# Two filler units carried in PSUM from the projection stage into the recurrence stage

### What is the reference?

```python
h = rmsnorm(x, g_pre)
s5_x, s5_z, rw_p, rw_z, pl_x, pl_z, gate_cols = jnp.split(h @ w_in, IN_SPLITS, axis=-1)
y_s5, ... = s5_mix(s5_x, ...)
y_rw, ... = rwkv_mix(rw_p, ...)
y_pl, ... = pool_mix(pl_x, ...)
u_s5 = (y_s5 * jax.nn.silu(s5_z)) @ w_up_s5
u_rw = (y_rw * jax.nn.silu(rw_z)) @ w_up_rwkv
u_pl = (y_pl * jax.nn.silu(pl_z)) @ w_up_pool
gates = jax.nn.sigmoid(gate_cols.astype(jnp.float32)).reshape(bt, t, N_BRANCH, D_MODEL)
merged = gates[:, :, 0] * u_s5 + gates[:, :, 1] * u_rw + gates[:, :, 2] * u_pl
out = merged.astype(x.dtype) @ w_o
return x + rmsnorm(out, g_post), ...
```

### Which lines change?

After the last unit of the projection stage, TensorE multiplies the first two filler units (384 columns each, 48 matmuls) into two PSUM banks that are now shared by both stages, and leaves them there. The recurrence stage counts them as done (eight pieces). The pieces that TensorE itself issues ahead of the first tile stay 24; each prompt tile's last segment, after its `ON` transposes, gets five pieces in place of six, so unit ends no longer fall on the same pieces of each tile.

```diff
+CARRIED = 2
...
+                def carried(u):
+                    n, (at, w), q = len(blocks), CH[u], (units + u) % R
+                    if u == 0:
+                        pe.wait_ge(lo_done, n + 1)
+                    pe.wait_ge(ev_done, units + u - 2)
+                    for k in range(KT):
+                        split_mm(pe, ps[q][:, 0:w], whi[n % R][:, k], wlo[n % R][:, k], e.h_hi[:, k, at:at + w], e.h_lo[:, k, at:at + w],
+                                 k == 0, k == KT - 1)
...
+                for u in range(CARRIED):
+                    carried(u)
...
-          "ON": 42, "end": 48}
+          "ON": 42, "end": 47}
...
-HEAD = {"lora": 12, "ssq": 20, "end": 24}
+HEAD = {"lora": 20, "ssq": 28, "end": 32}
...
-        fps = [ctx.enter_context(nc.psum_tensor(f"f_ps{i}", [P, 512], F32)) for i in range(2)]
+        fps = e.fps
...
-                issued = [0]
+                pe.sem_inc(f_mm, CARRIED)
+                issued = [CARRIED * PIECES]
...
+            e.fps = [fctx.enter_context(nc.psum_tensor(f"f_ps{i}", [P, 512], F32)) for i in range(2)]
...
-                e.proj_ps = [pctx.enter_context(nc.psum_tensor(f"proj_ps{i}", [P, 512], F32)) for i in range(RW)]
+                e.proj_ps = e.fps + [pctx.enter_context(nc.psum_tensor("proj_ps", [P, 512], F32))]
```

### What did one profiled run look like?

One profiled execution on the slowest core, in us unless ns is written; L12 is line 12 of the kernel. 1 busy time (PEld: TensorE's weight loads), 2 busy tenths in 40 slices (PEclk: granted clock), 3 DMA queues, 4 the chain that ended last, 5 costly groups with the idle time before them and its releaser, 6 DMA issues. The chain is left out here.

```text
span 1425.5 us, 32230 instructions
## 1 busy us (share of the span) xinstructions
PE 1334.1 (94%) x14048; PEld 1216.8 (85%) x14048; DVE 730.2 (51%) x1489; ACT 449.1 (32%) x809; POOL 415.8 (29%) x414
## 2 busy tenths in 40 slices
PE   5999999997999999999999999999999799796997
PEld 5898989997988989889898889899995699795875
DVE  6495534523445646372736546372635459764042
ACT  7122222121424325252524324252525321111131
POOL 7227556452131312122130313122110132244400
PEclk9999999998999999999999999999988999997999
DMA  8342323233512213131222213121232675433342
GB/s 226 83 108 70 108 70 93 75 97 96 154 59 76 75 43 94 58 94 58 70 67 77 70 54 95 46 82 57 69 147 82 183 230 152 115 89 95 104 153 69
DMA packets 165661, 136.98 MB, mean 96 GB/s; under 512 B 33743, under 2 KB 154624, under 8 KB 165392
## 3 DMA queue, kind: packets, MB, share of 16 engines
q1 hardware_dynamic: 159817, 125.03, 29.7%
q10 hardware_dynamic: 5703, 9.89, 2.2%
HBM read 91.36 MB, written 42.34 MB: 94 GB/s over the span
## 5 line engine op out<-in xcount | busy, mean ns | idle before, releaser
L363 PE MATMUL f_ps<-h_hi,fw_hi 128*128 128x384 f32 (+1 forms) x968 | 341.6, 353 | 20.9 <-ACTq L1333 6.5
L365 PE MATMUL f_ps<-h_hi,fw_lo 128*128 128x384 f32 (+1 forms) x968 | 318.5, 329 | 0.0
L1273 POOL TENSOR_TENSOR fw_lo<-fw,fw_hi 128x1024 fp32r<-128x1024 f32 x46 | 110.4, 2400 | 659.4 <-ACT fw_hi L1331 659.4
L364 PE MATMUL f_ps<-h_lo,fw_hi 128*128 128x384 f32 (+1 forms) x864 | 282.9, 327 | 0.0
L363 PEld LDWEIGHTS f_ps<-h_hi,fw_hi 128*128 128x128 f32 x968 | 183.7, 190 | 37.5 <-issue 16.2
L365 PEld LDWEIGHTS f_ps<-h_hi,fw_lo 128*128 128x128 f32 x968 | 183.9, 190 | 0.0
L364 PEld LDWEIGHTS f_ps<-h_lo,fw_hi 128*128 128x128 f32 x864 | 163.4, 189 | 3.9 <-issue 3.8
L1345 ACT ACTIVATE f_out<-f_ps 128x384 f32<-128x384 f32 (+1 forms) x108 | 51.1, 473 | 248.6 <-PE f_ps L365 248.3
L1702 DVE TENSOR_TENSOR t_m<-t_m,q 128x256 f32<-128x256 f32 (+1 forms) x66 | 27.6, 418 | 174.0 <-PE q L2099 174.0
L363 PE MATMUL proj_ps<-h_hi,fw_hi 128*128 128x384 f32 (+1 forms) x336 | 114.0, 339 | 1.1 <-PEq L229 1.1
L364 PE MATMUL proj_ps<-h_lo,fw_hi 128*128 128x384 f32 (+1 forms) x336 | 110.5, 329 | 0.0
(11 more groups left out here) (436 smaller groups left out, 2876.1 us busy)
## 6 DMA issues: line engine op xcount, KB each, us to landing
fw<-in_w_in_dram SPq DMA_DIRECT2D x50, 512.0 KB, 4.4
projected<-f_out SPq DMA_DIRECT2D x72, 192.0 KB, 2.0
projected<-proj_out SPq DMA_DIRECT2D x17, 544.5 KB, 2.9
f_out<-projected SPq DMA_DIRECT2D x48, 192.0 KB, 2.4
raw<-projected SPq DMA_DIRECT2D x8, 838.5 KB, 6.6
projected<-f_out SPq DMA_DIRECT2D x36, 160.0 KB, 1.8
branch_z<-projected ACTq DMA_DIRECT2D x8, 544.0 KB, 4.8
xt<-in_x_prompt_dram SPq DMA_DIRECT2D x8, 512.0 KB, 5.6
```

Of the source, the lines that this page charges most:

```text
L363: pe.matmul(out, whi, xhi, start=first, stop=False)
L364: pe.matmul(out, whi, xlo, start=False, stop=False)
L365: return pe.matmul(out, wlo, xhi, start=False, stop=last)
L1273: pool.tensor_tensor(wlo[:, g % 2], wst[:, g % 2], whi[:, g % 2].bitcast(F32), ALU.subtract).then_inc(fw_lo, 1)
```

### How fast was the old version?

| what | before |
|---|---|
| median of the runs | 1428.34 us |
| the profiled execution's own time, its span | 1427.25 us, 1425.5 us |
| TensorE (PE) busy, all stages | 1334.1 us, 94% |
| PE busy in 400 to 1030 us (seven tiles) | 88.36 to 89.42 us of each 90 us |
| granted clock in 400 to 1030 us | 1.00 |
| PE busy in 350 to 360 us (end of the projection stage) | 3.70 of 10 us, clock 0.66 |
| VectorE (DVE), ScalarE (ACT), GpSimd (POOL) busy | 51%, 32%, 29% |

### What did the forecast say?

In the prompt tiles TensorE is busy almost throughout but shares the pace with the feature chain through ScalarE and VectorE. Boundary 2.5, early split 1.0, later splits -1.5 sum to +2.0 us: 1430.3 us, range 1425.5 to 1433.0.

### What happened to the run time?

Slower: a run takes 0.94% more time than it did.

The changed kernel takes 1441.30 us (median of four runs, 1437.30 to 1442.27) against 1428.05 us for the kernel before in the same comparison: a ratio of 1.0094, 95% interval 1.0077 to 1.0111. It is slower by 13 us; the forecast was 1430.3 us in a range of 1425.5 to 1433.0. The profiled execution took 1440.46 us, with a span of 1438.7 us against 1425.5.

What follows compares the result with a forecast made beforehand.

Steps and rivals of the forecast that it cites:

- unit ends also shift: Prompt tiles: a weight split moves ahead of the decays in the first, about 1.0 us more; later tiles give 1.5 us back.
- removed pieces bring nothing: Prompt tiles: eight pieces less save 8.3 us of matmuls, but feature-transpose waits grow about 1.04 us per tile, returning nearly none.
- the 4.7 us that it gave to eight other tiles: Feature transposes: TensorE or its weight load already waits for VectorE's bC, 4.7 us over eight tiles besides the first's 2.3.
- The boundary: Stage boundary: carried units fill the 6.54 us idle gap but end after the old barrier; about 2.5 us delay passes on whole.
- The splits that were priced: Weight splits at block ends: 1.05 us ahead of the first tile's decays costs about 1.0 us; later tiles return 1.5 us.

### Why was the prediction wrong?

**The main cause.** The kernel became 13 us slower in the main because 47 pieces are not a whole number of units of four. Unit ends slip by one piece per tile against the fixed places at which ScalarE evacuates the two PSUM banks, and TensorE waits for the banks: 12.3 us in nine waits in the tiles, against 1.6 us before. Eight of the nine, 11.5 us, stand in tiles whose unit ends have slipped; the ninth, 0.85 us, stands in the first tile and is due to a weight split (below). With the same carry and the same eight pieces taken out as two whole units, the bank waits were 2.0 us and the kernel took 1432.9 us in place of 1441.3. With nothing carried and no piece removed, only all unit ends moved by two pieces in each tile (the splits move with them, but VectorE's wait for the decays stays at 0.98 us), it took 1443.2 us (1.0109 of the kernel before), with a bank wait of 2.33 us at each of seven tile ends where 0.23 us had stood.

**The step that failed.** The forecast said that "unit ends also shift" and priced only the weight splits that follow a block's last unit: 1.0 us lost in the first tile, 1.5 us won later. It put the wait of the unit itself at nothing: it left out that TensorE may run only two units ahead of ScalarE. The small bank wait of 0.23 us at the end of each tile showed that this distance was already used up. ScalarE's stretch from the first gate to the evacuation behind the decays takes 11.9 us before, in the changed kernel and with the ends moved by two, where no weight split falls into it. A unit that needs the bank freed there one piece (1.04 us) earlier waits about a piece longer. Before, that unit begins at piece 48, the tile's end. With ends one, two and three pieces later it begins at piece 45, 46 and 47, so three, two and one pieces earlier, and the bank waits of such tiles in the changed kernel were 3.0 and 3.1 us, 1.9 and 2.3 us, and 1.1 us.

**The sum, as measured.** Between the second row mix and the sample tile's the changed kernel takes 12.1 us more. Bank waits add 10.7 us (12.3 - 1.6). Waits for the next tile's features add 3.7 us (4.7 less 1.0 that lies earlier). Seven removed pieces save 7.3 us of matmuls. The rest, 5.0 us, is close to an estimate for the clock, which the forecast left out as well: around two bank waits and one feature wait of 2.0 to 2.3 us the granted clock of the stretch is below 1.00, and 12 x 0.14 + 10 x 0.17 + 12 x 0.14 = 5.1 us. The three waits (timeline, PE) and the windows of the changed kernel (stretch, length, busy us of each engine, granted clock, DMA share, GB/s), then one window of the kernel before at the same place of a tile:

```profile
482.79 0.66 PE L2129 MATMUL q<-ident,a_bC 128*128 128x128 f32 x4 [2.00 <-DVE a_bC L1667]
875.74 0.41 PE L364 MATMUL f_ps<-h_hi,fw_hi 128*128 128x384 f32 x1 [2.09 <-ACT f_out L1357]
957.98 0.59 PE L364 MATMUL f_ps<-h_hi,fw_hi 128*128 128x384 f32 x1 [2.32 <-ACT f_out L1357]
```

```profile
868.00:880.00 12.00, 8.89 (x47) 8.33 (x46) 10.85 (x18) 8.77 (x11) 3.06 (x2) 0.86 0.14 48
956.00:966.00 10.00, 8.02 (x38) 8.01 (x39) 9.83 (x12) 3.57 (x6) 5.47 (x3) 0.83 0.43 128
480.00:492.00 12.00, 10.00 (x220) 8.79 (x219) 8.30 (x17) 2.45 (x5) 4.68 (x4) 0.86 0.21 63
```

```profile
862.00:872.00 10.00, 9.77 (x62) 9.50 (x61) 9.59 (x11) 5.81 (x8) 4.46 (x3) 1.00 0.15 48
```

These are mixes of 2.4 and 1.2 GHz. The Trainium skill ("TensorE: Matmul & The Clock Gate", section "A second HAM failure mode: psum-queue depth-cycling") tells of a kernel whose TensorE idles between groups while it cycles PSUM banks, so that the clock falls and is won back; the trace agrees in two of the three stretches, the third stands behind a feature wait. Such a wait need not bring a fall: with the unit ends moved by two pieces, four of seven equal waits of 2.33 us stood in a stretch of 14 us at 0.88 and three in one at 1.00.

**What held: removed pieces bring nothing.** The forecast said that the pieces lie behind all that the next tile's features need from TensorE, so that less filler only makes it wait for them. With four pieces (4.1 us) taken from each of two tiles, the feature waits there were 2.94 and 3.87 us, and the tiles together took as long as before (634.8 against 634.6 us). That they took quite as long also needs the clock, which fell to 0.88 and 0.76 of full speed over 14 us around these waits. The forecast read the waits for the features too large: the 4.7 us that it gave to eight other tiles hold the first tile's wait a second time, on the weight load, and the other seven have 0.3 us each (timeline, PEld, first and second tile of the kernel before):

```profile
398.06 0.42 PEld L2116 LDWEIGHTS q<-ident,a_bC 128*128 128x128 f32 x4 [2.62 <-DVE a_bC L1655]
478.07 0.42 PEld L2116 LDWEIGHTS q<-ident,a_bC 128*128 128x128 f32 x4 [0.27 <-DVE a_bC L1655]
```

The conclusion stands even so: in the tiles that lost pieces and had no bank wait, TensorE waited for the features, 1.28 us in one tile of the changed kernel and 3.87 us with whole units.

**The boundary: right in size, wrong in its effect.** The forecast was that the carried units end behind the old barrier, so that the first tile starts 2.5 us later, and that this is passed on whole. From the end of the last projection matmul to the first row mix the trace shows 14.3 us against 11.4: 2.9 us later. But the first tile took 77.1 us to the next row mix in place of 79.6, so 2.5 us of it came back. One reason shows in the trace: before, 12 filler matmuls behind a wait of 1.67 us ran at the low clock (starts 0.32 us apart in place of 0.17), for 1.7 us; in the changed kernel the same wait is 1.42 us and they run at full clock. The remaining 2.6 us of the first row mix's delay lie ahead of the carried units. At that point the seven profiled executions differ by up to 5 us (last projection matmul at 347.3 to 352.4 us), also between kernels with the same projection stage, so this part is not put down to the change. With the bank waits gone the carry still brought no gain: with the eight pieces taken out as whole units the kernel took 1432.9 us against 1426.6.

**The splits that were priced.** The forecast was that a weight split of 1.05 us ahead of the decays lengthens the first tile's feature chain by 1.0 us, and that later tiles win 1.5 us. As lengths of the chain (from the lora matmuls to `bC`) both are right in size: it took 23.8 us in the first tile and 22.3 to 22.6 us in the six tiles behind it, against 22.7 before, so 1.1 us more and 1.7 us less in sum. As time of the kernel they are not. From the second row mix to the third, the stretch with the early split, the changed kernel took 82.2 us in place of 79.0: 0.6 us more for a bank, 2.0 us more for the features and an estimated 1.7 us (12 x 0.14) for the lower clock around that wait, less the 1.0 us of the removed piece. The six stretches behind it took 8.9 us more, mainly for the bank waits. Where the split comes early in each tile, with the carry and 48 pieces per tile, VectorE's wait for the decays was 1.88 us in place of 0.98, the bank wait 0.86 us in place of 0.23, and the kernel took 1438.3 us. Eight pieces more ahead of the first tile and no carry gave the same waits and 1437.4 us.

### What carries over to other kernels?

Where filler work is dealt out in pieces between dependent steps, change its amount by whole units, and by whole blocks if something follows a block's end: in this kernel its phase against the consumer's fixed places mattered more than its amount. Before taking work from an engine that looks full, look for the small waits that recur once per tile (here 0.23 us for a bank and some 0.3 us of the weight load at the features): both were the ones that grew here. Carrying results over a stage boundary in PSUM fills idle time, but the next stage then begins with full banks and must evacuate first (a wait of 2.92 us here, which is not shown to have cost time).

### What did the runs show of the hardware that was not expected?

A VectorE copy of 128x8 elements, 0.16 us in the kernel before, took 2.36 us while GpSimd subtracted two weight halves (carry with 48 pieces per tile; timeline, VectorE, then GpSimd):

```profile
559.02 2.36 DVE L1662 COPY sq_alpha<-kk 128x8 f32<-128x8 f32 x1
```

```profile
558.88 2.47 POOL L1285 TENSOR_TENSOR fw_lo<-fw,fw_hi 128x1024 fp32r<-128x1024 f32 x1 [2.71 <-ACT fw_hi L1343]
```

It ends with the GpSimd instruction (561.38 and 561.35 us). With the unit ends moved by two pieces, and so the splits, another instruction met the same subtraction: a VectorE product of 128x512, 0.68 us before, took 2.41 us. So where a weight split falls also decides which VectorE instruction of the feature chain is lengthened.
